# A decoder layer on eight cores: the first two feed forward weight pieces loaded in quarters, each behind a unit of the memory output projection

**Profiler page.** How to read it: one execution, slowest core, us unless ns; L and a number is a source line. 1 busy time by engine, 2 the same in 40 slices (tenths; PEclk the granted TensorE clock), 3 DMA queues, 4 the chain that set the end, 5 groups by cost and what they waited for, 6 DMA issues and landing times.

```text
span 1924.5 us, 32122 instructions; the slowest of 8 cores (1896.3 to 1924.5 us)
## 1 busy us (share of the span) xinstructions
PE 1627.9 (85%) x11952; PEld 1116.2 (58%) x11952; DVE 672.3 (35%) x1372; ACT 533.5 (28%) x1016; POOL 67.7 (4%) x135
## 2 busy tenths in 40 slices
PE   0799996786459399883677999999999999999995
PEld 0356563453348388772545666666666666666654
DVE  0332222362023115451642044433334444333156
ACT  1223231100135234652643511122221112222211
POOL 1000002100100000000000000000000000000000
PEclk9999998897779699997888999999999999999997
DMA  9945449974797634459455543344334424433436
GB/s 185 229 129 161 146 117 183 177 53 115 133 202 155 108 67 115 126 125 199 105 141 114 109 88 72 61 88 88 61 72 88 82 56 83 88 69 64 127 93 177
DMA packets 127975, 224.01 MB, mean 116 GB/s; under 512 B 10320, under 2 KB 107600, under 8 KB 123472
## 3 DMA queue, kind: packets, MB, share of 16 engines
q0 software_dynamic: 17696, 113.97, 33.2%
q1 hardware_dynamic: 110128, 107.99, 21.2%
HBM read 290.36 MB, written 45.54 MB: 175 GB/s over the span
## 4 chain that ended last, share of the span: by engine, by line
PE 75%; DMA 10%; DVE 6%; SPq 3%; ACT 3%; issue 2%; another core or an unknown queue 2%; ACTq 0%; DVEq 0%; POOL 0%; POOLq 0%
PE bank L965 23%; PE bank L996 19%; PE bank L612 6%; PE bank L625 6%; PE bank L797 5%; PE bank L1010 4%; SPq L1972 3%; DMA x<-xp 3%; DMA xr<-xm 2%; PE bank L692 2%; PE bank L597 2%; PE bank L680 2%; PE bank L737 1%; DMA vbufB<-v_scr 1%
## 5 line engine op out<-in xcount | busy, mean ns | idle before, releaser
L965 PE MATMUL bank<-mixed,w 128*128 128x384 bf16 (+1 forms) x3072 | 454.0, 310 | 18.4 <-DVE mixed L1638 18.4
L965 PEld LDWEIGHTS bank<-mixed,w 128*128 128x128 bf16 x3072 | 300.5, 98 | 167.3 <-issue 21.4
L996 PE MATMUL bank<-hid,w 128*128 128x384 bf16 (+1 forms) x2496 | 364.7, 308 | 0.0
L996 PEld LDWEIGHTS bank<-hid,w 128*128 128x128 bf16 x2496 | 243.3, 97 | 119.4
L1731 DVE TENSOR_TENSOR YA<-YA,bank 128x384 f32<-128x384 f32 (+1 forms) x288 | 138.3, 508 | 408.0 <-PE bank L996 398.8
L1364 ACT ACTIVATE rl<-bank 128x384 f32<-128x384 f32 (+1 forms) x192 | 87.5, 455 | 585.8 <-PE bank L965 585.8
L1731 DVE TENSOR_TENSOR YB<-YB,bank 128x384 f32<-128x384 f32 (+1 forms) x288 | 138.4, 509 | 29.3 <-PE bank L996 20.0
L612 PE MATMUL bank<-hT,wall 128*128 128x384 bf16 (+2 forms) x832 | 127.9, 313 | 20.7 <-DVE hT L1426 20.7
L797 PE MATMUL bank<-mixed,wo 128*128 128x256 bf16 (+1 forms) x1024 | 119.9, 277 | 3.6 <-DVE mixed L1597 3.6
L625 PE MATMUL bank<-wall,hT 128*128 128x512 bf16 x544 | 120.2, 383 | 0.0
L612 PEld LDWEIGHTS bank<-hT,wall 128*128 128x128 bf16 x832 | 82.3, 99 | 63.2 <-issue 26.0
(11 more groups left out here) (148 smaller groups left out, 1259.0 us busy)
## 6 DMA issues: line engine op xcount, KB each, us to landing
w<-w_ff_l POOLq DMA_DIRECT2D x32, 2048.0 KB, 14.8
wall<-w_in_l POOLq DMA_DIRECT2D x32, 512.0 KB, 38.5
x_scr<-Y SPq DMA_DIRECT2D x24, 512.0 KB, 7.5
wo<-w_out_l POOLq DMA_DIRECT2D x16, 512.0 KB, 20.8
x<-xp SPq DMA_DIRECT2D x8, 768.0 KB, 39.7
x<-xm SPq DMA_DIRECT2D x8, 768.0 KB, 8.6
vbufA<-v_scr SPq DMA_DIRECT2D x6, 1024.0 KB, 15.5
vbufB<-v_scr SPq DMA_DIRECT2D x6, 1024.0 KB, 41.3
```

The source lines that it names most:

```text
L965: m = pe.matmul(out=bk[:, 0:hi - lo], lhsT=w[:, ft, c, :], rhs=self.mixed[:, c, lo:hi], start=(c == 0), stop=(c == 15))
L996: m = pe.matmul(out=bk[:, 0:hi - lo], lhsT=self.w2[k % 4][:, cc, dc * 128:(dc + 1) * 128], rhs=self.hid[j % 3][:, cc, lo:hi], start=(cc == ...
```

**Old kernel.**

| | us |
|---|---|
| time, median of 3 | 1923.09 (1921.17 to 1924.01) |
| the profiled execution's own time | 1925.5 |
| its span (slowest core, 0; the cores go from 1896.3) | 1924.5 |
| TensorE busy in the span | 1627.9 (85%) |
| VectorE, ScalarE busy | 672.3 (35%), 533.5 (28%) |

**Reference program.**

```python
def trunk_layer(x, pos, pool_prev, k_past, v_past, mem_k, mem_v, wl):
    ...
    mixed = jnp.concatenate([pool_out, attn.astype(x.dtype).reshape(n, t, ATTN_WIDTH)], axis=-1)
    x = x + rmsnorm(jnp.einsum('nte,ed->ntd', mixed, w_out), g_mix_post)
    x = x + rmsnorm(memory_attention(rmsnorm(x, g_mem_pre), mem_k, mem_v, w_xq, w_xo), g_mem_post)
    hf = jnp.square(jax.nn.relu(jnp.einsum('ntd,df->ntf', rmsnorm(x, g_ffn_pre), w_ff1)))
    x = x + rmsnorm(jnp.einsum('ntf,fd->ntd', hf, w_ff2), g_ffn_post)
    return x, pool_state, new_k, new_v
```

**Patch.**

`pool_ffn` issues the first two pieces of W1 as four loads each, one for each quarter `ft` (512 of the 2048 kB). A quarter of piece 0 waits until unit 3, 7, 11 or 15 of XO of block 1 is summed; a quarter of piece 1 waits for the same units of block 2. All other loads keep their waits and their order. `pe_f1_unit` waits, for these two pieces, until the last quarter has landed; the wait stands before each unit of the first group of columns.

```diff
@@ def pe_f1_unit(self, j, gi, ft):
         bk = self.pe_room(("F1", j, gi, ft))
-        if gi == 0 and ft == 0:
+        if gi == 0 and j < 2:
+            pe.wait_ge(*self.d_wf[j]("f1", j, 3))
+        elif gi == 0 and ft == 0:
             pe.wait_ge(*self.d_wf[self.ff.index(("f1", j)) % 4]("f1", j))
@@ def pool_ffn(self):
         for k, (kind, j) in enumerate(self.ff):
+            if k < 2:
+
+                for ft in range(4):
+                    g.wait_ge(*(self.mm("XO", 1, 4 * ft + 3) if k == 0 else self.mm("XO", 2, 4 * ft + 3)))
+                    g.dma_start(out=self.w1[k][:, ft, :, :].rearrange("p c j -> p (c j)"),
+                                in_=self.w_ff1_l[j][:, 2048 * ft:2048 * ft + 2048]).then_inc(self.d_wf[k].up("f1", j, ft), 16)
+                continue
             if k == 2:
                 g.wait_ge(*self.mm("SM", 1))
```

**Predicted.** The prediction took the kernel, where the change acts, to be bound by a load of old rows behind big weight loads, not by an engine. Its terms: 1923 - 17 saved + 3 charged = 1909 us, range 1899 to 1917.

**Outcome.** The kernel now needs 0.9% less time.

| | before | after |
|---|---|---|
| undisturbed runs, us | 1921.17 to 1924.01 | 1905.34 and 1907.94 |
| ratio, 95% interval | | 0.991 [0.9889, 0.9932] |
| profiled execution: time, span of the slowest core | 1925.5, 1924.5 (core 0) | 1905.34, 1904.3 (core 6) |
| spans of all cores | 1896.3 to 1924.5 | 1881.6 to 1904.3 |

The two other runs after the change (2013.46 and 2142.63 us) had the cores of a die at a low clock and are left out. The change makes the kernel about 17 us faster (1922.8 x 0.009), with 13 to 21 us inside the interval. Measured again on another chip, the same kernel had a ratio of 0.994 [0.9915, 0.9966], about 12 us; the two intervals overlap.

What follows compares the result with a forecast made beforehand.

Steps and rivals of the forecast that it cites:

- What bounds the stage is a load, not an engine: Before block 3's update, VectorE idles 34.3 us for old rows queued beside big weight loads, and TensorE runs dry too.
- The gain is 14 to 21 us, by whether the rows wait for all or half of piece 0; 17 taken: Late rows come at about 884 us behind half of piece 0, saving 21, or 891 behind all, saving 14.
- Quarters and pacing of piece 0: Piece 0 spread behind XO of block 1; its first two quarters leave by about 865 us, ahead of the row load.
- the two cases of the prediction: Late rows wait for half of piece 0 and come at about 884 us, or for all, at about 891.
- Three us charged for piece 1 in its new place: Piece 1's 13 us of transfers move behind 927 us among row loads; 3 us charged for rows late there.
- TensorE does not wait for piece 1, and hands the gain on: Piece 1 is needed only some 50 us later; the feed forward rows behind, bound by TensorE, pass on the gain.
- The total, 17 saved and 3 paid, 14 us net: 1909 us: Whole kernel: 1923 - 17 + 3 = 1909 us, range 1899 to 1917; faster 0.9.
- The two terms: 17 us saved on the late row load, and 3 us charged for rows late beside piece 1 behind 927 us.
- The strongest way to the other side: Rows still wait for all of piece 0; piece 1's quarters delay block 2's updates by over 14 us; near 1929; slower 0.05.

Runs made afterwards that it cites:

- piece 1 put back: Against the changed kernel, piece 1 whole again and right behind the quarters of piece 0; ratio to the kernel before 1.0002 [0.9981, 1.0023].
- the kernel with whole pieces: Against the kernel before, one added wait: piece 1 leaves whole after unit 3 of XO of block 2, piece 0 whole too; ratio 0.9941 [0.9917, 0.9965].

**Why the prediction was right.**

The main cause of the measured 17 us (ratio 0.991 [0.9889, 0.9932] against 1922.8 us): piece 1 of the weights, 2048 kB, no longer shares the DMA engines with two loads of 520 kB of old residual rows, for which VectorE and with it TensorE stood still (TensorE's wait fell from 28.3 us on core 0 before to 12.3 on core 6 after). Moved alone, by a single wait and with both pieces whole, it gave 0.9941 [0.9917, 0.9965], the same as the entire change in the same rounds, 0.994 [0.9915, 0.9966]. With piece 0 in quarters as in the change, but piece 1 whole and right behind them, the ratio was 1.0002 [0.9981, 1.0023].

Three quantities are used below, each the median of the eight cores of a profiled run. The stage goes from the last matmul of WO to the first of the feed forward network. The late rows are VectorE's waits for the old rows in the first update of block 3, of its third and fourth part together. The next rows are its waits in the update that follows, the second of block 1.

Step by step:

- *What bounds the stage is a load, not an engine.* Right. VectorE's wait for the late rows fell from 31.4 to 17.9 us, and the stage shrank from 109.6 to 94.6 us.
- *The gain is 14 to 21 us, by whether the rows wait for all or half of piece 0; 17 taken.* The term came out at the lower end: 13.5 us of waits. The landing, forecast at 17.5 to 24.5 us after the issue (884 to 891 against 866.5), took 22. The reason given was only nearly right. The rows were said to come through when the queue of big loads is empty. They move all the time, but one packet for each packet of the weights: from 880 to 900 us before the change the two queues moved 217 and 215 packets, and 0.23 and 3.24 MB. A load of 520 kB in packets of 260 float32 values needs 512 turns, and with packets of 15 kB the weights end before it has had them: 55 row packets in the last 5 us beside the weights, 503 in the 3 us in which they ran out. So in effect the rows did wait for the end of the weights: in the two kernels with piece 1 moved and piece 0 whole they landed 0.1 to 1.6 us behind piece 0 on every core. Beside quarters of 3.9 kB the turns go three times as fast, and there the load ends by its own turns, at about the time at which piece 0 ends too. That fits with piece 0 whole and piece 0 in quarters giving the same wait, 18.1 and 17.9 us.
- *Quarters and pacing of piece 0.* The prediction left room for the rows to come once half of piece 0 had passed. The four quarters all left within 9 us, two before the first late row load and two right behind it; the rows landed on core 6 when three of the four had, between the two cases of the prediction. With piece 0 whole and unpaced the late rows cost 18.1 us against 17.9: nothing came of the pacing.
- *Three us charged for piece 1 in its new place.* Right in sign, too large: the next rows rose from 2.0 to 3.1 us. Two later row loads took 18.6 and 15.3 us to land there (issued at 912.7 and 918.6 on core 6) but were first used at 939.6 and 942.5, so their delay cost nothing.
- *TensorE does not wait for piece 1, and hands the gain on.* Right: the last quarter of piece 1 landed at 931.1 us on core 6, 21 us before the network began, and the network's first W1 stage lasts 83.3 us before and 82.8 after, on the slowest cores. Of the 20.2 us between the two slowest spans, 13.8 lie in the stage. Another 4.0 lie before it, where the two kernels do the same, and the rest behind it.
- *The total, 17 saved and 3 paid, 14 us net: 1909 us.* The time was 1905.3 and 1907.9 us, 17 us less than before. The two terms as measured give 12.4 us (13.5 less 1.1), the stage gave 15.0, and the second measurement of the same kernel gave a ratio of 0.994, about 12 us. So the mechanism holds, but that the forecast lay within 4 us of the first measurement is in part luck: the two measurements of the change themselves differ by over 5 us.
- *The strongest way to the other side, that piece 1 disturbs the updates of its new stage by more than it gives, with time at a low clock on top.* It did not occur. But a moved load can do such a thing: with piece 0 also moved behind the update of block 3, the late rows cost 8.6 us and the next rows 21.4, and nothing was gained over the change (0.994 [0.9913, 0.9966]). With the memory keys and values moved too, they cost 2.6 and 28.2 us, and the stage took 102.0 us against 94.6 with the change (ratio 0.9962 [0.9933, 0.9991]).

The Trainium skill, page "DMA: Bandwidth & Descriptors", section "Queues, rings and completion order", says that each DMA engine goes round the queue rows that have work and switches between them at packet boundaries. The traces agree, in packets as the profile counts them: 215 of the weights against 217 of the rows with whole pieces, 351 against 351 with quarters, 1074 against 1067 with pieces in sixteenths.

What stays open: why two of the eight cores gained nothing when both pieces left in sixteenths at the old place (ratio 0.9959 [0.994, 0.9978]), and how much of the row loads' time comes from the other cores' traffic; no run separated that.

**What to carry to other kernels.**

These runs suggest to start a large prefetch in a stretch where no small load is needed at once: read for each stretch not the DMA share but the time from a load's issue to its first use, and put the prefetch where that slack is longer than the prefetch lasts. Here one wait did it, and moving more only shifted the idleness to the next update (from 17.9 us at the first and 3.1 at the next to 8.6 and 21.4). Where the prefetch can't be moved, smaller pieces per partition give a small load on another queue a larger share (17.5% instead of 6.6% of the engines with packets of a quarter), at the price of slower weights. That has to go far enough: both pieces in quarters at the old place gained nothing (0.9999 [0.9985, 1.0013]), since the second row load still waited for the end of the weights; in sixteenths they gained 0.4% (0.9959 [0.994, 0.9978]).

**What the runs showed of the hardware.**

- The two DMA queues, while both had work, took turns packet by packet with weight packets of 15, 3.9 and about 1 kB beside row packets of about 1 kB. A row load of 512 kB landed in 4.2 us when the engines were free and one of 520 kB in 38.3 us beside whole pieces, in 22.2 beside quarters. The order of issue did not protect a load: one issued 2.8 us before a whole piece was still waited for 14.3 us.
- Issuing on SyncE's queue can itself take long when loads and stores pile up. It took 0.36 to 1.1 us as a rule, but 8.41 us with piece 1 put back, 7.61 us on core 6 with the change, and on core 2 of the kernel with whole pieces:

```profile
924.33 0.36 SPq L2026 DMA_DIRECT2D xr<-x_scr  x1
924.73 13.66 SPq L2045 DMA_DIRECT2D x_scr<-Y  x1
```

In this part of the kernel, every issue of more than 2 us, on all cores of all ten profiled runs, came while three or four earlier transfers of this queue had not landed. Most issues in that state still took about 0.5 us, so the cause stays open. In the kernel before, no issue of this stage took over 2 us on any core; with piece 1 in the new place the long one of core 6 lies where nothing waits for it (it ended at 926.6 us, and the next transfer was issued at 941.4).
